# Order of loads and TensorE pieces in the head of a gated conv/pool encoder layer

## The edit

The twelfth section is issued ahead of tile 6, tile 7's load also waits for the eleventh section (slot 10 of the ring), and the second section is issued ahead of tile 3. Root 1 is queued on GpSimd ahead of sections 8 and 9, root 2 ahead of the last three. On TensorE the piece of CA over columns 0 to 256 comes ahead of the third transpose; columns 256 to 512 of the first four sections are done in two halves of 128, the first of which begins ahead of the fourth transpose. In the second unit the BA and ZA pieces of `p1` come ahead of the transpose of tile 6, and the copy of tile 6 is queued behind the scaling of tile 7.

```diff
-        def phase0_ops(tl):
+        def phase0_ops(tl, after=()):
...
-                OP('pool' if 3 <= gi <= 6 else 'sp', lambda e, d: d(e.dma_start(out=wap(s.w), in_=tl.x)), writes=wres(s.w), dma=f"ldP{gi}" if 3 <= gi <= 6 else f"ldW{s.w}")
+                OP('pool' if 3 <= gi <= 6 else 'sp', lambda e, d: d(e.dma_start(out=wap(s.w), in_=tl.x)), reads=list(after), writes=wres(s.w), dma=f"ldP{gi}" if 3 <= gi <= 6 else f"ldW{s.w}")
...
-        tiles = [phase0_ops(tl) for tl in sb_info[0].tiles]
+        tiles = [phase0_ops(tl, [ring_res[10]] if tl.gi == 7 else []) for tl in sb_info[0].tiles]
...
-        seq(ld[0], ld[1], ld[2], setup_vec, sec, ld[3], *[sec] * 6, spread_gpre,
-            sq[0], rt[0], ld[4], sec, sec, dd[0], warm(5), tr[0], sq[1], rt[1], ld[5], sec, sec, dd[1], hc[0], warm(2), tr[1],
-            sq[2], rt[2], ld[6], sec, hc[1], dd[2], warm(2), part(p0, 0, 256, S_XA), tr[2],
-            sq[3], rt[3], hc[2], dd[3], part(p0, 0, 256, S_CA, S_BA), tr[3], hc[3], part(p0, 0, 256, S_ZA),
-            part(p0, 256, 512, *secs[:4]), part(p0, 0, 512, *secs[4:]))()
+        seq(ld[0], ld[1], ld[2], setup_vec, sec, sec, ld[3], *[sec] * 5, spread_gpre,
+            sq[0], rt[0], ld[4], dd[0], warm(5), tr[0], sq[1], rt[1], sec, sec, ld[5], dd[1], hc[0], warm(2), tr[1],
+            sq[2], rt[2], sec, sec, sec, ld[6], hc[1], dd[2], warm(2), part(p0, 0, 256, *secs[:2]), tr[2],
+            sq[3], rt[3], hc[2], dd[3], part(p0, 0, 256, S_BA), part(p0, 256, 384, *secs[:2]), part(p0, 0, 256, S_ZA), tr[3], hc[3],
+            part(p0, 256, 384, S_BA, S_ZA), part(p0, 384, 512, *secs[:4]), part(p0, 0, 512, *secs[4:]))()
...
-            'win': seq(part(p1, 512, 768, *secs[:2]), tr[6], hc[6], part(p1, 512, 768, *secs[2:]), sq[7], rt[7], dd[7],
+            'win': seq(part(p1, 512, 768, *secs[:4]), tr[6], sq[7], rt[7], dd[7], hc[6], part(p1, 512, 768, *secs[4:]),
                        part(p1, 768, 896, S_XA), tr[7], part(p1, 768, 896, *secs[1:3]))})
```

## The computation

```python
h = _rmsnorm(x, g_pre)
xa, ba, ca, za, xb, zb, ga, gb = split(h @ w_in)      # 8 x 1024 columns
ya = ((ba * conv3(ca * xa)) * silu(za)) @ w_a_out
d  = trailing_mean(xb) - xb                           # windows 2, 4, 8, 16 by channel group
yb = ((d @ w_grp) * pool_scale * silu(zb)) @ w_b_out
m  = sigmoid(ga) * ya + sigmoid(gb) * yb
x1 = x + _rmsnorm(m @ w_o, g_post)
out = x1 + (p @ w_ple) * sigmoid(x1 @ w_pgate)
```

## The kernel as it stood

| | |
|---|---|
| time, median of 3 runs | 771.55 us (770.22 to 772.3) |
| profiled execution | 770.29 us, span 768.8 us on the slowest core (2) |
| spans of the cores | 767.4 to 768.8 us |
| granted TensorE clock | 0.999 to 1.0 on all cores |
| TensorE matmul busy | 753.9 us, 98% |
| VectorE, ScalarE, GpSimd busy | 44%, 34%, 42% |
| chain that ended last | PE 93%, DMA 3%, POOL 1% |

### Its profile

One profiled execution on the slowest core, in us unless ns is written; L12 is line 12 of the kernel. 1 busy time (PEld: TensorE's weight loads), 2 busy tenths in 40 slices (PEclk: granted clock), 3 DMA queues, 4 the chain that ended last, 5 costly groups with the idle time before them and its releaser, 6 DMA issues.

```text
span 768.8 us, 13417 instructions; the slowest of 8 cores (767.4 to 768.8 us)
## 1 busy us (share of the span) xinstructions
PE 753.9 (98%) x4160; PEld 377.4 (49%) x4234; DVE 338.5 (44%) x541; ACT 260.3 (34%) x460; POOL 325.7 (42%) x474
## 2 busy tenths in 40 slices
PE   7999999999999999999999999999999999999997
PEld 3574444444444444444555455554555555554444
DVE  4656454444321212699544545455452212115445
ACT  4523322232233311556333233233231121225554
POOL 6234345556534433355423334554663322113452
PEclk9999999999999999999999999999999999999999
DMA  8929899665998668475256247642475543001532
GB/s 181 222 37 155 136 139 134 89 85 88 199 176 161 113 113 191 98 214 183 83 84 82 35 63 101 84 69 37 62 135 91 79 72 56 1 1 55 164 111 110
DMA packets 37271, 82.41 MB, mean 107 GB/s; under 512 B 4298, under 2 KB 5971, under 8 KB 37204
## 3 DMA queue, kind: packets, MB, share of 16 engines
q0 software_dynamic: 27536, 50.41, 44.4%
q1 hardware_dynamic: 9666, 31.13, 13.4%
q10 hardware_dynamic: 2, 0.00, 0.0%
HBM read 120.57 MB, written 9.27 MB: 169 GB/s over the span
## 4 chain that ended last, share of the span: by engine, by line
PE 93%; DMA 3%; POOL 1%; issue 1%; DVE 0%; ACT 0%; DVEq 0%; ACTq 0%; POOLq 0%
PE ps L615 41%; PE ps L778 30%; PE ps L834 8%; PE ps L888 7%; DMA ring<-w_in 3%; PE ps L899 2%; PE ps L737 2%; PE ps L575 2%; PE ps L872 1%; POOL ring L320 1%; PE ps L939 0%; POOL arena L425 0%; POOL stats L408 0%; DVE x1b L948 0%; PE ps L448 0%
## 5 line engine op out<-in xcount | busy, mean ns | idle before, releaser
L615 PE MATMUL ps<-hT,ring 128*128 128x512 bf16 (+1 forms) x1756 | 323.0, 344 | 1.1
L615 PEld LDWEIGHTS ps<-hT,ring 128*128 128x128 bf16 x1776 | 157.4, 98 | 163.5 <-issue 0.4
L778 PE MATMUL ps<-hT,ring 128*128 128x512 bf16 (+1 forms) x630 | 123.3, 347 | 0.5
L320 POOL DMA_DIRECT2D ring<-w_in x128 | 69.6, 548 | 85.0 <-PE ps L615 57.3
L800 DVE TENSOR_TENSOR arena<-ps,arena 128x512 f32<-128x512 f32 (+1 forms) x40 | 24.4, 611 | 149.7 <-PE ps L778 114.1
L808 POOL TENSOR_TENSOR mT<-arena 128x512 bf16<-128x512 f32 (+1 forms) x40 | 44.3, 1108 | 102.8 <-DVE arena L804 102.1
L778 PEld LDWEIGHTS ps<-hT,ring 128*128 128x128 bf16 x640 | 57.6, 98 | 60.3
L694 POOL TENSOR_TENSOR arena<-XB 128x526 f32<-128x526 f32 (+1 forms) x40 | 40.3, 1007 | 97.2 <-ACT XB L672 83.3
L916 POOL TENSOR_TENSOR arena<-hb,arena 128x512 f32<-128x512 f32 x30 | 50.8, 1694 | 46.1 <-DVE hb L911 44.8
L790 ACT ACTIVATE arena<-ps 128x512 f32<-128x512 f32 (+1 forms) x40 | 21.3, 533 | 133.8 <-PE ps L778 133.8
L778 PE MATMUL ps<-qT,ring 128*128 128x512 bf16 (+1 forms) x313 | 64.7, 346 | 0.3
(11 more groups left out here) (99 smaller groups left out, 756.2 us busy)
## 6 DMA issues: line engine op xcount, KB each, us to landing
ring<-w_in POOLq DMA_DIRECT2D x128, 256.0 KB, 6.3
arena<-xp SPq DMA_DIRECT2D x28, 512.0 KB, 6.7
yp<-arena SPq DMA_DIRECT2D x15, 512.0 KB, 3.7
ring<-w_a_out POOLq DMA_DIRECT2D x16, 256.0 KB, 6.8
ring<-w_b_out POOLq DMA_DIRECT2D x16, 256.0 KB, 6.4
arena<-xp POOLq DMA_DIRECT2D x4, 512.0 KB, 18.6
wo_sb<-w_o POOLq DMA_DIRECT2D x8, 256.0 KB, 9.0
wpg_sb<-w_pgate POOLq DMA_DIRECT2D x8, 256.0 KB, 6.1
```

The lines of the kernel that those rows point to most:

```text
L320: OP('pool', lambda e, d: d(e.dma_start(out=ring[:, slot, :, :], in_=ring_seq[i])), writes=[ring_res[slot]], dma=f"ring{slot}")
L615: ins = e.matmul(bank(bi)[:, 0:N], lhsT=sl[:, kk, :], rhs=hT[:, kk, k.rel:k.rel + N], start=(kk == 0), stop=(kk == 7))
L778: ins = e.matmul(bank(bi)[:, 0:N], lhsT=sl[:, kk, :], rhs=act[:, kk, k.rel:k.rel + N], start=(kk == 0), stop=(kk == 7))
```

## Expected

TensorE, busy 98% of the span, was taken to bound the kernel, so only its idle time in the head could be won. On the slowest core -1.26 + 0.76 = -0.5 us, giving 770.8 us, range 769.0 to 772.6.

## Timing with the edit

Run time stayed within half a per cent, up by 0.26%.

The changed kernel took 773.07 us (median of 22 runs, 770.69 to 776.18) against 771.46 us of the kernel before on the same chip: ratio 1.0026, 95% interval 1.0016 to 1.0036. It is slower by 0.16% to 0.36%, and above the predicted range. Where the spans of the eight cores lay between 767.4 and 768.8 us before, they now lie between 766.5 and 772.2 us in the profiled execution: two cores are faster than any of before, and three are slower than all of them. Runs in which one die ran at a lower clock from end to end are left out of every ratio.

The account below looks back on a forecast made before the run.

Parts of the forecast that it names:

- net gain of 0.5 us: Slowest core: 1.26 us of section wait removed, 0.76 us of narrower matmuls added, net -0.5 us.
- wait for the twelfth section: TensorE's wait ahead of 38.50 us on the slowest core, 1.26 us, would go because the section lands near 34 to 35.
- narrower matmuls: Four pieces of 256 columns become eight of 128 on TensorE; 64 narrow instead of 32 wide matmuls cost 0.76 us.
- help for that section: Tile 7 held until the eleventh section landed, so the twelfth lands near 34 to 35 us, not 38.2; no cost given.
- its square has slack: Tile 6's load moves back behind the twelfth section, but its square can come later without loss; no size given.
- the other cores without a gain: Cores within 1.4 us of the slowest; some wait little or not at all for sections, gain nothing and pay the split.
- The strongest way to the slower side: Late tile 6: its square blocks ScalarE's copy and silu, TensorE waits about 3 us, 774 us; slower by over 0.3%: 0.05.
- The first wait: TensorE's wait for the third section, 0.92 us ahead of 18.08 us on the slowest core, would stay unchanged.

Follow-up runs that it names:

- the repeat: The changed kernel, unedited, run again on another chip against the kernel before, beside the one without the hold on tile 7: ratio 1.0022 (1.0013 to 1.0032), 774.5 us.

## Afterwards

### Why the prediction was wrong

**The main cause.** The change holds back the load of the eighth row tile (tile 7) until the eleventh weight section has landed. With the hold the load goes out about 4 us later and lands almost as much later, and TensorE stands idle for it, for 0.31 to 3.05 us on the eight cores of the profiled execution. On the slowest of them the granted clock then shows 0.50, and the matmuls up to the end of the head (the first matmul of line 615) take 9.49 us instead of 6.92 on a core whose clock stayed up. With the hold alone taken out the kernel went from 1.0022 to 0.9976 of the time before, on the same chip.

**The step that failed.** The prediction was a net gain of 0.5 us: a wait for the twelfth section of 1.26 us removed, less 0.76 us for narrower matmuls. It named the hold on tile 7 only as help for that section, and gave it no price; of the tiles it judged only tile 6, "its square has slack". The term that was missing could be estimated from the trace of before: tile 7's load went out at 29.8 us and landed in 7.9 us, and when it went out the eleventh section was still under way, until about 32.6. Held until then, and with the same landing time, it lands at about 40.5 us; square and mean (1.5 us), root (0.55) and scaling (1.28) bring it to about 44, with the hand-overs between the engines later still. In the new order the copy of tile 6 (0.7 us) stands behind that scaling, and TensorE asks for its result at 43.3 to 44.5 us. There was no slack there, and what the load lost beyond the estimate went into the path: it went out at 32.7 to 34.6 us on the eight cores, and on the slowest (out at 33.6) the scaling ended at 45.9.

**One core was taken for all.** The sum was made for the core that was slowest before. That core (2) did gain in the profiled execution, 52.84 - 50.56 = 2.28 us at the end of the head, but that was luck of the execution: over the 22 runs its span lay between 766.5 and 773.7 us, and each of the eight cores was the slowest at least once. The time is that of the slowest core, and landing times differ from core to core: with the hold the load of tile 7 landed at 39.0 us on core 2 and at 42.1 to 42.4 us on cores 6 and 3. A wait that depends on DMA landing has to have slack on the core with the latest landing; the change turned equal spans (767.4 to 768.8 us) into unequal ones (766.5 to 772.2 us). Nor were the other cores without a gain at the wait for the twelfth section, as the prediction said of some: in the trace of before TensorE idled 0.69 to 1.99 us there on all eight (on three of them the profile puts it down to a copy on ScalarE), and in the profiled execution after on none.

**The clock was not in the sum.** The strongest way to the slower side was put as late work on ScalarE and about 3 us of waiting. Its size was right for the wait, but by luck: the wait was another one, behind tile 7, and on the slowest core it came with nearly as much again in slower matmuls. 2.74 us of waiting, 2.57 us of fallen clock and 0.39 us from earlier make up the 5.70 us between the slowest and the fastest core. On the other cores whose clock fell, in this trace and in the repeat on another chip, it cost 1.1 to 1.3 us, and it did not fall behind every wait: in the repeat one core waited 3.42 us and stayed at 1.00, while another fell behind 2.05 us.

**What was right, and two terms that were mis-sized.** The wait for the twelfth section did go in the changed kernel; in the repeat up to 0.6 us of it was left, on two cores. The first wait, for the third section, was said to stay. On core 2 it shrank from 0.92 to 0.62 us, and the matmuls behind it began at 16.52 us instead of 18.08; on core 0 there was none before and 1.07 us after. The narrower pieces were priced at 0.76 us, by setting the full length of a row of narrow matmuls (1.06 us) against the distance between two starts for the wide ones (0.87), whose own row is 1.03 us long. From the matmuls of the third section to the transpose of tile 4 core 2 took 18.08 to 31.01 before, 12.77 us without a wait of 0.16, and 16.52 to 29.68 after, 13.16 us, so there the split cost 0.39 us. On core 2 both errors were to the good side. Over all eight cores TensorE reached the transpose of tile 4 only 0.2 us earlier on the mean (30.2 us before, 30.05 after).

**The order of VectorE's queue makes the late load dearer, but is not the cause.** With the copy of tile 6 put back ahead of the scaling of tile 7 and the hold kept, the kernel took 1.0004 of the time before (0.9992 to 1.0017), and TensorE waited up to 4.44 us at the transpose of tile 7 instead. With both undone it took 0.9975, as with the hold alone undone, so without the hold the order costs nothing. With the hold it adds about 1.1 us between the landing of tile 7 and the end of the head (11.5 us against 10.4), on cores whose clock stayed up. In the changed kernel VectorE idled 3.53 us ahead of the scaling while the copy behind it had its input. The Trainium skill, TensorE: Matmul & The Clock Gate, section "Architectural detail: the array is 16× 32×32, not 1× 128×128", calls the queues of ScalarE and VectorE "strict FIFO". The trace agrees: the copy runs at 45.84 us, right behind the scaling at 44.63, though its input was there at 42.0.

**Holding a load back bought no speed for it.** The load of tile 7 took 7.2 to 9.1 us to land with the hold and 7.3 to 9.2 us without. The Trainium skill, DMA: Bandwidth & Descriptors, section "Issuing engines are not separate DMA queues", says that transfers started by different engines run on the same 16 DMA engines and interleave. The trace is in line with it: with tile 7, started from SyncE's queue, out of the way, tile 6, started from GpSimd's, landed about 1.6 us earlier on the mean (37.0 against 38.6 us), while tile 7 landed 3.6 us later (42.35 against 38.71). The hold moved the delay from tile 6 to tile 7. This also bears on the slack claimed for tile 6: without the hold TensorE waits up to 1.84 us at its transpose.

**What stays open.** Without the hold the rest of the change ran 0.24% (0.14% to 0.33%) faster than the kernel before, but where that gain lies is not settled. In the traces the head without the hold ends at 51.8 to 53.3 us, no earlier than in the trace of before (51.5 to 52.8): part of what the twelfth section no longer costs is taken back by the later tile 6 (waits of 0.5 to 1.8 us at its transpose on most cores). The kernel before was profiled on the first chip only. In the timed runs beside it on the other chip the slowest core of before had a clock of 0.997 as a rule and a span of 771.3 us, without the hold 1.000 and 769.4 us, so part of the gain is likely a clock that does not fall, but no trace of before shows it there. A run with 8 added matmuls in the idle time, meant to price the fallen clock by itself, gave 1.0011 (0.9999 to 1.0022), which overlaps the changed kernel; a gap of 2.74 us was left in it. Why the clock falls behind one wait and not behind a longer one stays open too.

### What to carry to other kernels

When a load is ordered behind another one, follow its data to the last engine that needs it, queue by queue, and compare the result with the moment at which the bottleneck engine asks, on the core with the latest landing. When the same change queues other work behind that data, the late load gets dearer still. Here a wait of TensorE of 2 to 4.4 us cost another 1.1 to 2.6 us wherever the granted clock fell behind it, so moving a short certain wait (1.26 us for a section) into an occasional longer one was a bad exchange.

### What the runs showed of the hardware that was not expected

An idle stretch of TensorE of 3.05 us in a kernel that keeps it 98% busy was followed by 0.50 of the clock from 46 to past 52 us, although matmuls ran back to back again from 47.58 us on. The length of the idle stretch alone did not decide it: the clock fell behind stretches of 2.05 us and stayed up behind others of 2.70 and 3.42 us, in one execution. With the clock up, the matmuls from that wait to the end of the head took 6.92 or 6.93 us on every such core; with a fallen clock they took 8.06 to 9.49 us. A load held back by 3.8 us on the mean landed 3.6 us later: it got hardly faster for it, and the load ahead of it landed 1.6 us earlier.
